# The opening of a one-core kernel: first head's q and k by plain products, in the order in which the data arrive

## The chip, the cores and the metric

The kernel runs on 1 core of a Trainium2 chip, as one program with five engines that run side by side: TensorE (PE, products and transposes, with its weight loads PEld), VectorE (DVE), ScalarE (ACT), GpSimd (POOL) and SyncE (SP), which mostly issues transfers. Engines wait for each other on semaphores; each executes its own instructions in order. The metric is the device time of one execution in microseconds; a run's time is the median of its executions.

## The reference

One inference step of a trunk with two layers, in fp32, over 640 tokens (512 of a sample, 128 of a prompt) of width 1024. Layer 0 mixes tokens by retention with 4 heads, layer 1 by latent attention; a mixture of 16 experts follows each. What matters here is the start of layer 0:

```python
sh1, sc1, g1, sh2, sc2, g2 = ada_params(cond, w_ada[i], b_ada[i])   # silu(cond) @ w_ada + b_ada, in six parts
h = rmsnorm(x, norm1[i]) * (1.0 + sc1) + sh1                        # own sh1, sc1 for prompt and sample
q, k, v, g_f, g_b = jnp.split(h @ w_in, [hk, 2 * hk, 2 * hk + hv, 2 * hk + 2 * hv], axis=-1)
```

So q and k of the first head need all of x (2.6 MB), the shift and the scale (two of the six parts of w_ada, 8 MB) and 2 MB of w_in. After them come v and two gates of the same head (2 MB of weights each), the scan over chunks of 128 tokens, and the other heads.

## The kernel before

Every engine has one function; the order of its work is the order of its code. Weights go through a ring of five slots of 2 MB in `wr` (`ring_full0` to `ring_full4` count their loads); `hT` behind the ring holds the normalised, modulated input, transposed, as 8 slices of 128 features (k) by 640 tokens. PSUM has eight banks.

The opening, in the order of the code:

- SP (L580 to L603) issues seven small vectors, the five tiles of x (`FIRST_TILES`: two of the sample, the prompt, two of the sample), then four chunks of w_ada, 512 columns each (chunks 0 and 1 are the shift, 2 and 3 the scale; `PRE_CHUNK_ORDER` is 0, 2, 1, 3), then the q and k weights of head 0 (L610 to L614), and after a wait for the last chunk's sum the value weights.
- ScalarE makes the decay tables (L1614 to L1626) as soon as the small vectors are in, then silu of the conditioning (L1628) and the squares of x (L1693). POOL makes 1/rms (L819, L820), DVE the normalised tiles (L2000), TensorE transposes them (L980).
- A chunk is a product of silu(cond) with 512 columns of w_ada (`chunk`, L942: four row groups side by side), a copy to `stage` (L1647), four small products that add the row groups and turn the result (`chunk_sum`, L968), and a copy to `mod` (L1651). `PRE_ORDER` takes chunk by chunk, product and sum. After chunks 0 and 2 `mod_half(0)` on DVE (L1961, L1962) has scale and shift of the features 0 to 511, after 1 and 3 `mod_half(1)` those of the rest.
- The modulation is done while the transposes are copied from PSUM to `hT`: ScalarE the features 0 to 511 (`norm_evac`, L1673), DVE the others (`h_evac`, L1990). All of DVE's wait for both halves.
- Then `products(0, 0, 0)`: the q/k product of head 0 over the 512 sample tokens by a scheme of seven products of half-size blocks instead of eight, P1 to P7 (L1092, eight calls each), with sums of blocks of `hT` (`x_sums`, L2093), of weights (L2105 to L2111) and of results (L2114 to L2123) on DVE; between P1 and P2 the prompt's columns by plain products (L1111, 32 calls). `products(0, 1, 1)` does the same for v, with the prompt's rows on L1114. Every product of fp32 operands is two instructions in the trace.

The heads 1 to 3 run the same functions in a loop. A load into a slot is released by a count of TensorE's products that used it last:

```python
                if first:
                    sp.wait_ge(S("st_mm"), prod_no(h, 0, "P3"))
                    load_slice(0, 1, 0, SLOTS_FIRST[0])
```

Of the kernel before, what the change touches and what calls it, by code (L numbers as in the profile page):

```python
# [85 lines left out]
T_BANK = {0: (4, 6, 0, 2, 4), 2: (0, 0, 0, 0, 0)}  # L86
# [37 lines left out]
def swapped(n, i):  # L124

    return int(n == 0 and i in (2, 3))
# [60 lines left out]
def build(nc, a, out):  # L187
    ctx = ExitStack()
    with ctx:
# [218 lines left out]
        xn = [R["y"][:, 0:2048].rearrange("p (b d) -> p b d", b=2), A["xn"].rearrange("p (b d) -> p b d", b=2)]  # L408
        junk = {0: R["v"][:, 0:D], 1: wr[:, 12288:12288 + D], 2: M["xgT"][:, 0:D], 3: wr[:, 16896:16896 + D], 4: M["h2"][:, D:2 * D]}
# [169 lines left out]
        def _(sp):  # L579
# [188 lines left out]
        def _(pool):  # L768
# [13 lines left out]
            for j, (st, base, cm) in enumerate(((1, 0, -1), (-1, 0, 1), (1, 1, 0), (-1, P, 0))):  # L782
# [21 lines left out]
            pool.wait_ge(S("set_a"), 10)  # L804
            mf, mb = mask[:, 0:4, :], mask[:, 4:8, :]
            g.affine_select(out=mf, in_=mf, compare_op=ALU.is_ge, fill=0.0, base=0,
                            pattern=[[0, 4], [1, P]], channel_multiplier=-1).then_inc(S("gset"), 1)
            g.affine_select(out=mb, in_=mb, compare_op=ALU.is_ge, fill=0.0, base=0,
                            pattern=[[0, 4], [-1, P]], channel_multiplier=1).then_inc(S("gset"), 1)

# [105 lines left out]
        def _(pe):  # L916
# [1033 lines left out]
        def _(dve):  # L1950
# [102 lines left out]
            for i in range(4):  # L2053
                normalise(i)
# [570 lines left out]
```

## Time and profile before

| what | us |
|---|---|
| median of 3 runs | 1753.54 (1752.75 to 1754.6) |
| the profiled execution | 1754.49 |
| its span | 1752.9 |
| TensorE busy | 1678.6 |
| VectorE, ScalarE, GpSimd busy | 704.6, 259.7, 184.8 |
| mean granted TensorE clock | 0.989 of 2.4 GHz |

The span is the time from the first to the last instruction of the profiled execution; the rest of its time lies around the program. A busy engine isn't one at its peak: products are pipelined, and their ends are modelled.

### The profile page before, as it was taken

How to read it: one execution, taken by the hardware profiler on the slowest of the kernel's cores; microseconds unless marked ns; L12 is line 12 of the kernel's file. 1: busy time of each engine (PE TensorE's matmuls, PEld its weight loads, DVE VectorE, ACT ScalarE, POOL GpSimd, SP SyncE). 2: the span in 40 equal slices, each digit the busy share in tenths (PEclk: the TensorE clock that was granted, in tenths of full speed). 3: DMA queues.
4: the chain of work that ended last, by engine and by line, in shares of the span. 5: the costliest groups of instructions: out<-in, count | busy, mean ns of one | idle time of the engine just before them, and what ended most of it. 6: DMA issues, size and time to landing. Idle time of an engine off the chain costs nothing.

```text
span 1752.9 us, 17372 instructions
## 1 busy us (share of the span) xinstructions
PE 1678.6 (96%) x6368; PEld 950.4 (54%) x6368; DVE 704.6 (40%) x1195; ACT 259.7 (15%) x554; POOL 184.8 (11%) x280
## 2 busy tenths in 40 slices
PE   4999999999999999999999999899999999999996
PEld 2864474644755456654456444355666665654442
DVE  1425543356333553336573332322333334533324
ACT  5000000000000000000121111132223321111111
POOL 2000100001000110001101222110000000022222
PEclk9999999999999999999999999999999999999998
DMA  8532462014610163102666999850000033579994
GB/s 317 213 144 96 156 227 93 0 48 173 222 48 0 66 242 135 48 0 96 203 253 226 347 344 341 293 167 0 25 9 20 7 78 139 198 240 342 341 344 152
DMA packets 159074, 280.21 MB, mean 160 GB/s; under 512 B 11396, under 2 KB 106392, under 8 KB 153896
## 3 DMA queue, kind: packets, MB, share of 16 engines
q1 hardware_dynamic: 144616, 236.39, 38.5%
q0 software_dynamic: 8960, 32.56, 7.1%
q10 hardware_dynamic: 5440, 10.49, 1.7%
q8 instruction: 36, 0.59, 0.1%
q14 instruction: 22, 0.18, 0.0%
HBM read 246.04 MB, written 33.37 MB: 159 GB/s over the span
## 4 chain that ended last, share of the span: by engine, by line
PE 81%; SPq 10%; DMA 4%; DVE 2%; issue 1%; ACT 0%; POOL 0%; POOLq 0%; DVEq 0%; ACTq 0%
PE banks L1092 11%; PE banks L1168 11%; PE banks L1067 8%; PE banks L1358 6%; SPq L666 5%; PE banks L1490 4%; PE banks L1599 4%; SPq L667 4%; PE banks L1164 3%; PE banks L1236 3%; PE banks L1375 3%; PE banks L1246 2%; PE banks L1224 2%; PE banks L1524 2%; PE banks L1546 2%; PE banks L1525 2%
## 5 line engine op out<-in xcount | busy, mean ns | idle before, releaser
L1358 PE MATMUL banks<-wr,arena 128*128 128x512 f32 x512 | 226.4, 595 | 9.5 <-DMA wr<-in_moe_w_down 8.5
L1168 PE MATMUL banks<-wr 128*128 128x512 f32 x432 | 191.4, 592 | 0.0
L1092 PE MATMUL banks<-wr 128*128 128x256 f32 x768 | 170.9, 381 | 0.0
L1358 PEld LDWEIGHTS banks<-wr,arena 128*128 128x128 f32 x512 | 94.7, 190 | 120.1 <-issue 117.6
L1092 PEld LDWEIGHTS banks<-wr 128*128 128x128 f32 x768 | 146.4, 191 | 23.1 <-issue 3.7
L1067 PE MATMUL banks<-wr,arena 128*128 128x512 f32 x320 | 141.2, 596 | 1.3 <-ACT arena L1706 1.3
L1168 PEld LDWEIGHTS banks<-wr 128*128 128x128 f32 x432 | 80.0, 190 | 91.2 <-issue 91.2
L1375 PE MATMUL banks<-wr,arena 128*128 128x512 f32 x256 | 115.4, 593 | 0.9 <-ACT arena L1822 0.9
L1067 PEld LDWEIGHTS banks<-wr,arena 128*128 128x128 f32 x320 | 59.8, 191 | 71.2 <-issue 70.8
L886 POOL DMA_INDIRECT acc_dram<-arena,put_ids x30 | 60.5, 2016 | 267.7 <-DVE arena L2381 267.7
L2366 DVE SCALAR_TENSOR_TENSOR arena<-banks,slot_w,arena 128x256 f32<-128x256 f32 x32 | 15.5, 484 | 172.7 <-ACT arena L1818 172.7
L2381 DVE TENSOR_TENSOR arena<-banks,arena 128x1024 f32<-128x1024 f32 x32 | 39.2, 1224 | 83.5 <-PE banks L1375 83.5
L1375 PEld LDWEIGHTS banks<-wr,arena 128*128 128x128 f32 x256 | 46.3, 190 | 48.3 <-issue 46.9
L1599 PE MATMUL banks<-wr,arena 128*128 128x512 f32 x160 | 69.6, 593 | 0.0
L836 POOL TENSOR_TENSOR arena<-arena 128x256 f32<-128x256 f32 x32 | 23.3, 733 | 379.5 <-DVE arena L2123 379.5
L2202 DVE BATCH_NORM_STATS2 st<-banks 128x6 f32<-128x512 f32 x40 | 28.0, 699 | 81.6 <-PE banks L1236 64.6
L1236 PE MATMUL banks<-arena 128*128 128x512 f32 x128 | 60.1, 592 | 0.0
L2073 DVE TENSOR_TENSOR arena<-banks,arena 128x512 f32<-128x512 f32 x40 | 27.6, 691 | 78.7 <-PE banks L1067 78.5
L1164 PE MATMUL banks<-wr 128*128 128x512 f32 x128 | 55.7, 593 | 0.0
L1490 PE MATMUL banks<-arena 128*128 128x512 f32 (+1 forms) x192 | 54.5, 434 | 1.1 <-DVE wr L2476 1.1
L1731 ACT ACTIVATE arena<-arena 128x512 f32<-128x512 f32 x24 | 15.1, 629 | 247.0 <-DVE arena L2182 114.1
L2511 DVE TENSOR_REDUCE smx<-banks 128x1 f32<-128x640 f32 (+1 forms) x40 | 28.7, 718 | 52.2 <-PE banks L1525 52.0
(324 smaller groups left out, 2190.9 us busy)
## 6 DMA issues: line engine op xcount, KB each, us to landing
wr<-in_w_ada SPq DMA_DIRECT2D x24, 2048.0 KB, 7.6
wr<-in_moe_w_gate SPq DMA_DIRECT2D x32, 1024.0 KB, 14.2
wr<-in_moe_w_up SPq DMA_DIRECT2D x32, 1024.0 KB, 16.7
wr<-in_moe_w_down SPq DMA_DIRECT2D x32, 1024.0 KB, 16.0
wr<-in_ret_w_in SPq DMA_DIRECT2D x12, 2048.0 KB, 14.2
wr<-in_ret_w_in SPq DMA_DIRECT2D x8, 1024.0 KB, 11.6
wr<-in_ret_w_out SPq DMA_DIRECT2D x4, 2048.0 KB, 7.5
arena<-mod_rows_dram SPq DMA_DIRECT2D x14, 512.0 KB, 7.2
```

Source lines behind the costliest of these rows:

```text
L666: sp.dma_start(gu[:, :, 1, :], w_u[l][e]).then_inc(S(f"w_full{b}"), 16)
L667: sp.dma_start(dn, w_d[l][e]).then_inc(S(f"w_full{b}"), 16)
L886: g.indirect_dma_start(out=acc[l], out_offset=bass.IndirectOffsetOnAxis(ap=put_ids[:, e:e + 1], axis=0), in_=ysb[:, b, :], in_offset=None, ...
L1067: mm = mmul(bank[6 + hf][:], yT[:, t % 2, j, :], ring(slot)[:, j * D + hf * 512:j * D + hf * 512 + 512], start=(j == 0), stop=(j == 3))
L1092: mm = mmul(dst[:, r * 256:r * 256 + 256], lhs, rhs, start=(start and r == 0 and k == 0), stop=(k == 3), skip_group_check=True)
L1164: mm = mmul(dst, hT[:, k, TS:T], ring8(2 + int(tile))[:, k, :], start=(k == 0), stop=(k == KT - 1))
L1168: mm = mmul(dst, X[X_OF[p]][:, k, cols], W[p][:, k, :], start=(k == 0 and p not in ("P2", "P7", "P3")), stop=(k == 3), skip_group_check=True)
L1236: mm = mmul(bank[5][:], qd[:, u % 2, j, :], St[:, r, j, :], start=False, stop=(j == 1))
L1358: mm = mmul(bank[2][:], xgT[:, e.par, k, :], expert_w(e.buf)[0][:, k].rearrange("p g f -> p (g f)"), start=(k == 0), stop=(k == KT - 1))
L1375: mm = mmul(bank[4 + 2 * e.par + hf][:], gactT[:, e.par, j, :], expert_w(e.buf)[1][:, j, hf * 512:hf * 512 + 512], start=(j == 0), stop=(j ...
L1490: mm = mmul(dst, lhs(k), rhs(k), start=(k == 0), stop=(k == nk - 1))
L1599: mm = mmul(bank[4 + hf][:], oTb[:, t % 2, k, :], w_o[:, k, hf * 512:hf * 512 + 512], start=(k == 0), stop=(k == KT - 1))
```

## The change

For head 0 alone, q and k are now computed by plain products (`first_qk`), k slice by k slice: for each of the eight k, four products with the 512 sample columns into banks 4 to 7 and four with the 128 prompt columns into bank 3. ScalarE and DVE copy the five banks out (`first_copies`). The other heads and v keep the scheme of seven products.

The loads go in the order chunk 0, chunk 2, rows 0 to 511 of the q/k weights, chunk 1, chunk 3, rows 512 to 1023. The products of chunks 0 and 2 come in a pair, then their sums; products and sums of chunks 1 and 3 stand behind the k steps 0, 1 and 2. `mod_half` stays; the transposes are copied to `hT` unmodulated (`first_evac`, whole banks of 128x512) and modulated in place afterwards, by DVE for the sample (`modulate`, four instructions of 128x512 a half), by ScalarE for the prompt (`modulate_prompt`).

The tiles of x are issued from ScalarE's queue, at its start. ScalarE squares x first; silu of the conditioning comes between; the decay tables (`decays`) come after the last chunk, and POOL's masking of them after 1/rms. The transposes of the small vectors come behind those of the first tile. The slots of chunks 0, 1 and 3 change; the value weights wait only for chunk 0's product (slot 1), the first gate's weights for the last sum. Counts that follow from all this change too (`evac_no`, and the numbers waited for on `set_a`); for the later layers they stand for the same points. The three idle products are gone.

```diff
-PRE_ORDER = [(kind, c) for c in PRE_CHUNK_ORDER for kind in ("part", "sum")]
+PRE_ORDER = [(kind, c) for pair_of in (PRE_CHUNK_ORDER[:2], PRE_CHUNK_ORDER[2:]) for kind in ("part", "sum") for c in pair_of]
...
-PRE_SLOTS = (2, 3, 4, 1)
+PRE_SLOTS = (1, 2, 4, 3)
...
-            for t in FIRST_TILES:
-                src = a["x_prompt"][0] if t == PT else a["x_sample"][0, ORDER[t] * P:(ORDER[t] + 1) * P, :]
-                sp.dma_start(x[:, t, :], src).then_inc(S(f"x_back{t}"), 16)
-
-            for c in PRE_CHUNK_ORDER:
-                load_chunk(0, c, PRE_SLOTS[c])
+            def load_qk(half):
+
+                rows_of = slice(4 * half, 4 * half + 4)
+                for off, at in ((0, 0), (RH * DK, DK)):
+                    sp.dma_start(ring8(0)[:, rows_of, at:at + DK], w_ret[:, rows_of, off:off + DK])\
+                        .then_inc(S(f"ring_full{4 * half}"), 16)
+
+            for half, pair_of in enumerate(((0, 2), (1, 3))):
+                for c in pair_of:
+                    load_chunk(0, c, PRE_SLOTS[c])
+                if half:
+                    sp.wait_ge(S("proj_done"), PRE_ORDER.index(("part", 2)) + 1)
+                load_qk(half)
 
...
-                for off in (0, RH * DK):
-                    at = off + h * DK
-                    dst = ring8(0)[:, :, 0:DK] if off == 0 else ring8(0)[:, :, DK:2 * DK]
-                    src = w_ret[:, :, at:at + DK] if first else w_ret[:, :, bass.ds(at, DK)]
-                    load(0, dst, src)
+                    for off in (0, RH * DK):
+                        dst = ring8(0)[:, :, 0:DK] if off == 0 else ring8(0)[:, :, DK:2 * DK]
+                        load(0, dst, w_ret[:, :, bass.ds(off + h * DK, DK)])
...
-                    if s == 1 and first:
-                        sp.wait_ge(S("proj_done"), PRE)
+                    if first and s < 3:
+                        sp.wait_ge(S("proj_done"), 1 if s == 1 else PRE)
...
-            pool.wait_ge(S("set_a"), 10)
-            mf, mb = mask[:, 0:4, :], mask[:, 4:8, :]
...
             rstd(0)
+            pool.wait_ge(S("set_a"), 13)
+            mf, mb = mask[:, 0:4, :], mask[:, 4:8, :]
...
-            pe.wait_ge(S("vec_in"), 112)
             pe.wait_ge(S("gset"), 20)
-            tpose(bank[7][:, 0:P], vraw[:], ident[:])
-            tpose(bank[7][:, P:P + 20], vraw2[:], ident[0:20, 0:20]).then_inc(S("rows_T"), 1)
...
                 if j >= 3:
                     pe.wait_ge(S("proj_evac"), j - 2)
+                else:
+                    pe.wait_ge(S("hTa"), 3)
+                    pe.wait_ge(S("hTd"), 3)
...
-                        mm = mmul(bank[j % 4][32 * g:32 * g + 32, :], cond[:, 2 * k:2 * k + 32], ring8(s)[:, k, :],
+                        mm = mmul(bank[j % 3][32 * g:32 * g + 32, :], cond[:, 2 * k:2 * k + 32], ring8(s)[:, k, :],
...
-                    mm = mmul(bank[j % 4][:, 2 * m:2 * m + 2], stage[:, tile_cols(m)], pick2, start=True, stop=True)
+                    mm = mmul(bank[j % 3][:, 2 * m:2 * m + 2], pre_stage[part % 2][:, tile_cols(m)], pick2, start=True, stop=True)
...
-            pe.wait_ge(S("set_a"), 19)
-            pe.wait_ge(S("pick2_set"), 3)
-            pe.wait_ge(S("set_a"), 21)
-            norm_T(0, xn[0], (0, 1))
-            for j, (kind, c) in enumerate(PRE_ORDER):
+            def pre(j):
+
+                kind, c = PRE_ORDER[j]
                 if kind == "part":
                     chunk(j, PRE_SLOTS[c])
                 else:
                     chunk_sum(PRE_ORDER.index(("part", c)), j)
-                if j == 5:
-                    pe.wait_ge(S("proj_evac"), 6)
-                    norm_T(0, xn[0], (2,))
-            pe.wait_ge(S("proj_evac"), PRE)
-            norm_T(0, xn[0], (3, 4))
-            pe.wait_ge(S("hTa"), 3)
-            idle_products(1, 3)
+
+            def first_qk(slot):
+
+                w = ring8(slot)
+                for k in range(KT):
+                    if k % 4 == 0:
+                        pe.wait_ge(S(f"ring_full{k}"), full[k].next(2))
+                    pe.wait_ge(S("hTd"), NT + k + 1)
+                    pe.wait_ge(S("hTa"), NT + k + 1)
+                    for b in range(4):
+                        mm = mmul(bank[4 + b], w[:, k, tile_cols(b)], hT[:, k, 0:TS], start=(k == 0), stop=(k == KT - 1))
+                        if k == KT - 1:
+                            mm.then_inc(S("st_mm"), 1)
+                        mm = mmul(bank[3][:, tile_cols(b)], w[:, k, tile_cols(b)], hT[:, k, TS:T],
+                                  start=(k == 0 and b == 0), stop=(k == KT - 1), skip_group_check=True)
+                        if k == KT - 1:
+                            mm.then_inc(S("st_mm"), 1)
+                    for j in {0: (4,), 1: (5,), 2: (6, 7)}.get(k, ()):
+                        pre(j)
+
+            norm_T(0, xn[0], range(1))
+            pe.wait_ge(S("vec_in"), 112)
+            tpose(bank[7][:, 0:P], vraw[:], ident[:])
+            tpose(bank[7][:, P:P + 20], vraw2[:], ident[0:20, 0:20]).then_inc(S("rows_T"), 1)
+            norm_T(0, xn[0], range(1, 3))
+            pe.wait_ge(S("set_a"), 3)
+            norm_T(0, xn[0], range(3, NT))
+            pe.wait_ge(S("pick2_set"), 3)
+            for j in range(4):
+                pre(j)
...
-                if f:
+                if f == 0:
+                    pe.wait_ge(S("st_d"), h * 32 + 4)
+                elif not isinstance(h, int):
                     pe.wait_ge(S("st_a"), copy_no(h, 0, "C11"))
-                elif not first:
-                    pe.wait_ge(S("st_d"), h * 32 + 4)
                 product("P1", True)
+                if f and isinstance(h, int):
+                    pe.wait_ge(S("st_a"), copy_no(h, 0, "C11"))
...
-                if f == 0 and first:
-                    pe.wait_ge(S("hTa"), 4)
-                    pe.wait_ge(S("hTd"), 3)
...
-                pe.wait_ge(S("ring_full0"), full[0].next(2))
-                products(h, 0, 0)
-                if not first:
+                if first:
+                    first_qk(0)
+                else:
+                    pe.wait_ge(S("ring_full0"), full[0].next(2))
+                    products(h, 0, 0)
...
-            act.wait_ge(S("vec_in"), 112)
-            ch.link(A_(lg[:], lg[:], ACT.Exp))
...
+            for t in FIRST_TILES:
+                src = a["x_prompt"][0] if t == PT else a["x_sample"][0, ORDER[t] * P:(ORDER[t] + 1) * P, :]
+                act.dma_start(x[:, t, :], src).then_inc(S(f"x_back{t}"), 16)
+            def decays():
+
+                act.wait_ge(S("vec_in"), 112)
+                ch.link(A_(lg[:], lg[:], ACT.Exp))
...
-                A_(stage[:], bank[n % 4], ACT.Copy).then_inc(S("proj_evac"), 1)
+                A_(pre_stage[n % 2], bank[n % 3], ACT.Copy).then_inc(S("proj_evac"), 1)
...
-            for i, t in enumerate(FIRST_TILES):
+            def first_square(i):
+
+                t = FIRST_TILES[i]
                 act.wait_ge(S(f"x_back{t}"), 16)
                 if i:
                     act.wait_ge(S("sq"), i)
                 A_(junk[0], x[:, t, :], ACT.Square, accum_out=ss[:, t:t + 1]).then_inc(S("sq"), 1)
+
+            def first_evac(i):
+
+                act.wait_ge(S("tr"), i + 1)
+                A_(hT[:, 0:4, tile_cols(FIRST_TILES[i])], bank[T_BANK[0][i]].rearrange("p (k n) -> p k n", k=4), ACT.Copy)\
+                    .then_inc(S("hTa"), 1)
+
+            def modulate_prompt(half):
+
+                act.wait_ge(S("modA"), half + 1)
+                act.wait_ge(S("hTa"), NT)
+                act.wait_ge(S("hTd"), NT)
+                for k in range(4 * half, 4 * half + 4):
+                    A_(hT[:, k, TS:T], hT[:, k, TS:T], ACT.Identity, scale=a1[:, 0, k, 1:2], bias=mod[:, 0, k, 1:2])\
+                        .then_inc(S("hTa"), 1)
+
+            for i in range(3):
+                first_square(i)
+            first_evac(0)
+            first_square(3)
+            act.wait_ge(S("rows_T"), 1)
+            A_(cond[:, 0:16].rearrange("p (k c) -> p c k", c=2), bank[7][:, 112:128].rearrange("p (c k) -> p c k", c=2), ACT.Silu)\
+                .then_inc(S("set_a"), 1)
+            A_(vt1[:], bank[7][:, 0:P], ACT.Copy).then_inc(S("set_a"), 1)
+            A_(vt2[:], bank[7][:, P:P + 20], ACT.Copy).then_inc(S("set_a"), 1)
+            first_evac(1)
+            first_square(4)
+            for i in range(2, NT):
+                first_evac(i)
             for j, (kind, c) in enumerate(PRE_ORDER):
                 if kind == "part":
                     chunk_stage(j)
                 else:
                     chunk_evac(c, j)
-                for i in {3: (0,), 5: (1,), 7: (2, 3, 4)}.get(j, ()):
-                    norm_evac(0, 0, i)
+                if j % 4 == 3:
+                    modulate_prompt(j // 4)
+            decays()
...
+            def first_copies():
+
+                for b in range(2):
+                    act.wait_ge(S("st_mm"), 2 * b + 1)
+                    A_(qk4[:, 0, b, 0:TS], bank[4 + b], ACT.Copy).then_inc(S("st_a"), 1)
+                act.wait_ge(S("st_mm"), 8)
+                A_(qk4[:, :, :, TS:T], bank[3].rearrange("p (c j n) -> p c j n", c=2, j=2), ACT.Copy).then_inc(S("st_a"), 1)
...
-                product_copies(h, 0)
                 if first:
-                    act.wait_ge(S("set_a"), 10)
-                    act.wait_ge(S("set_a"), 18)
+                    first_copies()
...
-            for i in range(4):
+            def first_evac(i):
+
+                dve.wait_ge(S("tr"), i + 1)
+                v.tensor_copy(hT[:, 4:8, tile_cols(FIRST_TILES[i])], bank[T_BANK[0][i] + 1].rearrange("p (k n) -> p k n", k=4))\
+                    .then_inc(S("hTd"), 1)
+
+            def modulate(half):
+
+                dve.wait_ge(S("modA"), half + 1)
+                dve.wait_ge(S("hTa"), NT)
+                dve.wait_ge(S("hTd"), NT)
+                for k in range(4 * half, 4 * half + 4):
+                    v.tensor_scalar(hT[:, k, 0:TS], hT[:, k, 0:TS], a1[:, 0, k, 0:1], mod[:, 0, k, 0:1], ALU.mult, ALU.add)\
+                        .then_inc(S("hTd"), 1)
+
+            normalise(0)
+            for i in range(1, NT):
                 normalise(i)
-            dve.wait_ge(S("set_a"), 21)
+                first_evac(i - 1)
+            first_evac(NT - 1)
+            dve.wait_ge(S("set_a"), 3)
             dve.wait_ge(S("proj_evac"), 4)
             mod_half(0)
-            normalise(4)
+            modulate(0)
             dve.wait_ge(S("proj_evac"), PRE)
             mod_half(1)
-            for i in range(NT):
-                h_evac(0, 0, i)
+            modulate(1)
...
-                        dve.wait_ge(S("hTa"), NT)
-                        dve.wait_ge(S("hTd"), NT)
+                        dve.wait_ge(S("hTa"), NT + KT)
+                        dve.wait_ge(S("hTd"), NT + KT)
...
+            def first_copies():
+
+                dve.sem_inc(S("st_d"), len(ADDS) - 2)
+                for b in range(2, 4):
+                    dve.wait_ge(S("st_mm"), 2 * b + 1)
+                    v.tensor_copy(qk4[:, 1, b - 2, 0:TS], bank[4 + b]).then_inc(S("st_d"), 1)
...
-                product_sums(h, 0, 0)
-                if not first:
+                if first:
+                    first_copies()
+                else:
+                    product_sums(h, 0, 0)
```

## Rows read from the trace of the kernel before

**Rows 1.** The page: TensorE's busy time, and the chain's shares by engine
```profile
PE 1678.6 (96%) x6368; PEld 950.4 (54%) x6368; DVE 704.6 (40%) x1195; ACT 259.7 (15%) x554; POOL 184.8 (11%) x280
...
PE 81%; SPq 10%; DMA 4%; DVE 2%; issue 1%; ACT 0%; POOL 0%; POOLq 0%; DVEq 0%; ACTq 0%
```

**Rows 2.** Chain in order of time, 0 to 130 us: start, length, what
```profile
15.06 19.94 DMA wr<-in_w_ada
...
35.13 3.60 PE banks L942 x16
...
39.50 1.04 PE banks L968 x8
...
46.19 4.77 PE banks L1092 x16
50.96 7.14 PE banks L1111 x64
58.10 24.18 PE banks L1092 x112
82.28 6.87 PE banks L1114 x16
```

**Rows 3.** Timeline of SP's queue: start us, us issuing, line, what, count
```profile
3.71 0.90 SPq L600 DMA_DIRECT2D x<-in_x_sample  x2
...
6.86 2.87 SPq L589 DMA_DIRECT2D wr<-in_w_ada  x1
...
78.86 0.37 SPq L589 DMA_DIRECT2D wr<-in_w_ada  x1
```

**Rows 4.** DMA issues at 3.7 and 6.9 us; last column us to landing
```profile
x<-in_x_sample SPq DMA_DIRECT2D x1, 512.0 KB, 4.2
...
wr<-in_w_ada SPq DMA_DIRECT2D x1, 2048.0 KB, 17.1
```

**Rows 5.** Windows: busy us of each engine, granted clock, DMA share, GB/s
```profile
10.00:15.00 5.00, 0.00 (x0) 0.00 (x0) 0.00 (x0) 4.97 (x16) 1.22 (x2) 1.00 1.03 406
...
21.20:23.90 2.70, 2.03 (x17) 0.44 (x16) 0.75 (x1) 0.59 (x1) 0.96 (x1) 1.00 1.05 388
...
31.50:35.10 3.60, 2.12 (x16) 1.83 (x16) 0.40 (x1) 2.13 (x6) 0.00 (x0) 1.00 1.06 376
35.10:38.80 3.70, 3.56 (x16) 0.69 (x16) 0.35 (x1) 0.04 (x1) 0.00 (x0) 0.54 1.10 348
...
43.00:45.90 2.90, 2.90 (x14) 2.90 (x15) 2.90 (x10) 1.49 (x5) 0.00 (x0) 0.50 1.03 380
45.90:50.80 4.90, 4.90 (x19) 4.10 (x18) 4.76 (x10) 0.55 (x2) 0.00 (x0) 0.71 1.05 396
```

**Rows 6.** Timeline of ScalarE, first 15 us: start us, us, line, what, count
```profile
0.94 1.28 ACT L1614 ACT_TABLE_LOAD   x1 [0.94 <-PEq L2608]
...
8.26 2.44 ACT L1624 ACTIVATE arena<-arena,lg 128x128 f32<-128x128 f32 x8
...
14.65 1.07 ACT L1693 ACTIVATE arena<-x 128x1024 f32<-128x1024 f32 x1
```

**Rows 7.** Timeline, 16 to 53 us; first row from tile wr: min/median/max ns
```profile
L1990 DVE TENSOR_SCALAR wr<-banks,a,mod x20: 400/402/411, 41.5 to 47.5; 128x128 f32<-128x128 f32 x20
...
16.77 0.75 DVE L2000 TENSOR_SCALAR arena<-x,rs 128x1024 f32<-128x1024 f32 x1 [12.24 <-POOL rs L820]
...
24.94 1.92 PE L942 MATMUL banks<-wr,cond 128*32 128x512 f32 x16
...
33.49 1.10 PE L980 MATMUL banks<-ident,arena 128*128 128x128 f32 x8 [0.27 <-ACT mod L1651]
...
40.77 0.37 DVE L1961 TENSOR_TENSOR mod<-mod,vt 128x8 f32<-128x8 f32 x2 [5.33 <-ACT mod L1651]
...
44.94 1.50 ACT L1673 ACTIVATE wr<-banks,mod,a 128x128 f32<-128x128 f32 x4 [1.41 <-PE banks L980]
...
48.02 4.75 DVE L2093 TENSOR_TENSOR wr<-wr 128x1024 f32<-128x1024 f32 x4
```

More of the change, by code:

```diff
@@ L85 @@
 RAW_BANK = (4, 2)
[L86 removed]
+T_BANK = {0: (4, 2, 0, 6, 4), 2: (0, 0, 0, 0, 0)}
 R_BANK = (2, 6)
@@ L121, in gate_copy, with evac_no @@
     return h * 18 + (7 + GCOPIES.index(name))
-def swapped(n, i):
-    return int(n == 0 and i in (2, 3))
+def evac_no(n, t):
+    return n * NT + t + (KT + 1 if n else 1)
 def slices_done(h):
@@ L822, in _ @@
             rstd(0)
+            pool.wait_ge(S("set_a"), 13)
+            mf, mb = mask[:, 0:4, :], mask[:, 4:8, :]
+            g.affine_select(out=mf, in_=mf, compare_op=ALU.is_ge, fill=0.0, base=0,
+                            pattern=[[0, 4], [1, P]], channel_multiplier=-1).then_inc(S("gset"), 1)
+            g.affine_select(out=mb, in_=mb, compare_op=ALU.is_ge, fill=0.0, base=0,
+                            pattern=[[0, 4], [-1, P]], channel_multiplier=1).then_inc(S("gset"), 1)
             def head(h, per):
@@ L1000, in router @@
                 n = 2 * l + 1
-                pe.wait_ge(S("hTa"), n * NT + t + 1)
-                pe.wait_ge(S("hTd"), n * NT + t + 1)
+                pe.wait_ge(S("hTa"), evac_no(n, t))
+                pe.wait_ge(S("hTd"), evac_no(n, t))
                 if t:
@@ L1080, in products @@
             def products(h, f, slot):
-                first = isinstance(h, int)
                 B = w_blocks(f, slot)
@@ L1118, in products @@
                 product("P2", False)
-                if f == 0 and not first:
+                if f == 0:
                     pe.wait_ge(S("ada_act"), h * 2 + 2)
@@ L1612, in _ @@
             ch = Chain(act, S("act_step"))
-            act.wait_ge(S("vec_in"), 112)
-            ch.link(A_(lg[:], lg[:], ACT.Exp))
-            ch.link(A_(lg[:], lg[:], ACT.Copy, scale=-1.0))
-            act.wait_ge(S("gset"), 20)
-            A_(cdec[:], lg[:], ACT.Exp, scale=float(P)).then_inc(S("set_a"), 1)
-            for r in range(2):
-                ch.link(A_(lgk[:, 4 * r:4 * r + 4], lg[:, 4 * r:4 * r + 4], ACT.Copy, scale=pf[:, r:r + 1]))
-            A_(kdec[:], lgk[:], ACT.Exp).then_inc(S("set_a"), 1)
@@ L1621, in _ @@
-            for r in range(2):
-                ch.link(A_(dist[:, r, :], dist[:, r, :], ACT.Relu))
-            for c in range(8):
-                A_(mask[:, c, :], dist[:, c // 4, :], ACT.Exp, scale=lg[:, c:c + 1]).then_inc(S("set_a"), 1)
-            for c in range(8):
-                A_(qdec[:, c, :], dist[:, 2 + c // 4, :], ACT.Exp, scale=lg[:, c:c + 1]).then_inc(S("set_a"), 1)
-            act.wait_ge(S("rows_T"), 1)
-            A_(cond[:, 0:16].rearrange("p (k c) -> p c k", c=2), bank[7][:, 112:128].rearrange("p (c k) -> p c k", c=2), ACT.Silu)\
-                .then_inc(S("set_a"), 1)
@@ L1630, in _ @@
-            A_(vt1[:], bank[7][:, 0:P], ACT.Copy).then_inc(S("set_a"), 1)
-            A_(vt2[:], bank[7][:, P:P + 20], ACT.Copy).then_inc(S("set_a"), 1)
+            for t in FIRST_TILES:
[4 more added lines that the diff above has]
+                ch.link(A_(lg[:], lg[:], ACT.Exp))
+                ch.link(A_(lg[:], lg[:], ACT.Copy, scale=-1.0))
+                act.wait_ge(S("gset"), 20)
+                A_(cdec[:], lg[:], ACT.Exp, scale=float(P)).then_inc(S("set_a"), 1)
+                for r in range(2):
+                    ch.link(A_(lgk[:, 4 * r:4 * r + 4], lg[:, 4 * r:4 * r + 4], ACT.Copy, scale=pf[:, r:r + 1]))
+                A_(kdec[:], lgk[:], ACT.Exp).then_inc(S("set_a"), 1)
+                for r in range(2):
+                    ch.link(A_(dist[:, r, :], dist[:, r, :], ACT.Relu))
+                for c in range(8):
+                    A_(mask[:, c, :], dist[:, c // 4, :], ACT.Exp, scale=lg[:, c:c + 1]).then_inc(S("set_a"), 1)
+                for c in range(8):
+                    A_(qdec[:, c, :], dist[:, 2 + c // 4, :], ACT.Exp, scale=lg[:, c:c + 1]).then_inc(S("set_a"), 1)
```

36 lines of the change are left out of this document (18 added, 18 removed).

## The prediction, made before the changed kernel was run

> **What bounds the kernel now.** I read the page first. TensorE is busy for 96% of the span and carries 81% of the chain that ended last [rows 1], so a change is worth what it takes off TensorE's path. The diff touches only what happens before the first head's value projection, and the chain in order of time says what holds the end there [rows 2]. The reader is to see three stretches in it. Until 35.00 us the chain is SP's issues and the transfers of the four w_ada chunks; the last one lands at 15.06 + 19.94 = 35.00. From 35.13 to 46.19 it is preparation: a chunk product (3.60 us, nearly twice its usual length), its copy and sums, the modulation, transposes, idle products. From 46.19 on it is products without a gap: P1 (4.77), the prompt columns (7.14), then 112 instructions of L1092 in 24.18 us, 0.216 each. Only 96 of those belong to q and k; the last 16 are the value projection's P1. So the q/k product ends at 82.28 - 16 x 0.216 = 78.8 us. SP's wait for it agrees: the issue that it releases is at 78.86 [rows 3]. This is the mark to compare: **the value projection starts at 78.8 us**.
>
> Behind the mark nothing has a clock time of its own: TensorE's counters release the loads of the first head (the one at 78.86 too), and I found no other clock in the code. A mark that comes earlier by some amount moves the end by that amount.
>
> **The stream of weights.** SP issues the first x tile at 3.71 and chunk 2 at 6.86 [rows 3]; they land 4.2 and 17.1 us later [rows 4], at 7.9 and 24.0. From 24.0 to 35.0 two chunks come, 5.5 us each, and the DMA engines are full, at 376 to 406 GB/s until chunk 3 is nearly in [rows 5]: the opening is bound by bytes. The q/k weights come last, and no product of q/k runs before every chunk is through.
>
> The change alters two things here. The x tiles go out from ScalarE's queue, whose first instruction ran at 0.94 [rows 6]; the seven small loads that precede them on SP now go beside them. The lead is at most 3.71 - 0.94 = 2.77 us, less 1.28 if the table load (same row) still stands ahead of the issues, and nothing if the two queues slow each other. And half the q/k weights come after two chunks. With 5.5 us a chunk and the full lead: chunk 0 at 15.7, chunk 2 at 21.2, the first q/k half at 24.0, chunk 1 at 29.4, chunk 3 at 34.9, the second half at 37.6, the value weights at 43. Bounds for chunk 2: 21.2 and 24.0. I take 21.9, between the two cases of the table load: only queues that slow each other would cost the whole lead, and one queue alone already fills the engines.
>
> **Up to the first product.** Before, ScalarE's first square waits until 14.65 although its tile landed at 7.9: the exponentials of the decays are ahead of it [rows 6]. After, it follows the data. If x and chunk 0 share the engines evenly, the last tile lands with chunk 0 at 15.7. From a square's start to its normalise take 16.77 - 14.65 = 2.1, the normalise 0.75, eight transposes 1.1 [rows 6, 7]: 19.7, some 20.0 with the semaphores. The first chunk product takes 1.9 [rows 7], to 22.0; chunk 2 is there. Its product ends at 23.9. Now the sums of both in a row, 2 x 1.04 [rows 2], to 26.0 (the second copy, under 0.8 between product and sums there, lies beside the first sum). The evacuation takes 40.77 - 40.54 = 0.2 and the three small DVE operations 0.6, up to 26.8 [rows 2, 7]. Then the first modulated 128x512 slice on DVE, a form that the trace lacks: between 0.40 (128x128) and 0.75 (128x1024) [rows 7]; I take 0.5, nearer the short form. ScalarE's prompt slice, 1.50 for four, runs beside it. So the first q/k product starts at 27.4 instead of 46.19.
>
> **The product itself.** Per k it has four 128x512 and four 128x128 products, each of two instructions. L1114 gives 6.87/16 = 0.429 for the first form, L1111 7.14/64 = 0.112 for the second [rows 2]: 4 x 2 x (0.429 + 0.112) = 4.33 per k, 34.6 for eight. The seven products of 16 instructions at 0.216 with the prompt columns make 7 x 3.45 + 7.14 = 31.3, so dropping the seven-product scheme loses 3.3 us of TensorE time; it is inside the 34.6. Between the k steps stand two chunk products (2 x 1.92) and two sums (2 x 1.04): 5.9. Together 40.5 us, and 27.4 + 40.5 = 67.9.
>
> Covers: chunk 1 is needed at 31.7 and lands at 29.4; chunk 3 at 38.0 and 34.9; the second weight half at about 50 and 37.6; the second modulation is issued one k step (4.33) before its use and needs about 1.8. The thinnest is chunk 1, 2.3 us: if it is later, the rest comes onto the path. The decays on ScalarE (two runs of eight exponentials, 2.44 each, a table load, some small ones), POOL's masking and DVE's sums S1 to S4 (4.75) [rows 6, 7] move behind the second modulation, about 47 to 60 us, under the last k steps; DVE is needed again at 67 and the masks after the value projection, near 101. A further table load, for the gates' silu, falls under that projection. SP's wait before the second weight half holds the value weights behind it: passed at 24, needed at 68. The gate weights wait for the last sum as before, some 5 us later, and have until 101. The four copies at the end lie under the value projection's P1, 3.45.
>
> **The clock** is the unknown term. It was granted in full up to 35 us, at 0.54 in 35.1 to 38.8, 0.50 in 43.0 to 45.9 and 0.71 in 45.9 to 50.8 [rows 5], that is 1.2 GHz for the product of chunk 3 (3.60 instead of 1.92) and at the start of P1 (4.77 instead of 3.45), each time after small products and waits. After the change the same kind of stretch lies at 24 to 27.4. Bounds: 0, and 6.8 (both early chunk products at half speed, 3.4; the first 6.8 us of q/k, 3.4). I take 2.6: the half-speed stretch around P1 is at least 5.7 us long (43.0 to 48.7, which the mean of 0.71 gives); begun between 26.0, when TensorE runs dry, and 27.4, such a one reaches 4.3 to 5.7 us into the product and costs half of that.
>
> The Trainium skill speaks against the start of this sum: by "TensorE: Matmul & The Clock Gate", Part 1, the throttled state is the default and only sustained activity releases it. The trace disagrees there: the first chunk products ran at 1.00 after 10 us of idling [rows 5, 7]. By the rule they would cost 3.4 more, which is the rival of half speed below.
>
> **The sum.** Value projection at 67.9 + 2.6 = 70.5 against 78.8: 8.3 us less. The profiled execution took 1754.49 us, for a span of 1752.9; that gives 1746.2. The median of the runs, 1753.54, lies 0.95 lower, and against it I predict **1745.2 us**.
>
> **Rivals.**
> *Half speed longer* (0.13): the early chunk products run at 1.2 GHz and the clock comes back only well inside q/k, the whole 6.8. For: sparse work before it, and half speed at just this point before. Against: full clock up to 35 us. Gain 8.3 - 4.2 = 4.1, 1749.4 us.
> *No clock loss and the full lead* (0.12): 2.6 and 0.7 more, perhaps 0.5 from x tiles that come sooner; gain 12, 1741.5 us.
> *Given back later* (0.06): the end is set by transfers that don't move. For: SP's queue has 10% and DMA 4% of the chain [rows 1]. Against: every such load waits for a TensorE counter. Then no change, 1753.5 us.
> *Slower* (0.05): the chunk products and sums between the k steps keep letting the clock fall, so that q/k runs at 1.2 GHz most of the way. Each us so costs 0.5; the gain is gone when some 16 us more than I assumed run so, that is if half speed lasts to about 49 us; up to 70 us the time would be 1764. For: a fall followed on the stretch 31.5 to 35.1, 2.12 busy of 3.60 [rows 5]. Against: these pieces are 1 to 2 us each between 4.33 us of dense products.
>
> **The numbers.** The forecast holds 0.64, with 5.5 to 11 us of gain (1742.5 to 1748). The range reaches to the half-speed and the full-lead rivals: 1741 to 1750. A measurement of this kernel can tell about 0.2%, 3.5 us, from no change: faster 0.88 (forecast, full lead and most of half speed), same 0.07 (given back, rest of half speed), slower 0.05.
>
> **What would show it.** The first x tile lands near 5 us, chunk 2 at 21 to 22; the first 128x512 product of q/k starts at 26 to 29; the chunk products and sums between k steps wait for no DMA; the products there take 0.43 us each after at most 6 us; the value projection starts near 70; from there every line takes as long as before. Wrong would be: a DMA wait ahead of chunk 1's product; half speed beyond 35 us; a wait for DVE or ScalarE between the last k step and the value projection's prompt columns; a gap before the attention products because the masks are late.

## The result, and the profile after

The changed kernel takes **1758.88 us**, median of 7 runs (1750.10 to 1759.39); the kernel before beside it takes 1753.04. The ratio is 1.0025, 95% interval 1.0013 to 1.0036: some 4 us slower, where 8.3 us less was forecast. One of the seven runs of before (2548.15) was disturbed and is left out of the ratio. The profiled execution took 1757.12 us, for a span of 1755.5.

**The opening went nearly as forecast.** The chain in order of time, after (start, length, what):

```profile
4.38 18.12 DMA wr<-in_w_ada
22.64 3.20 PE banks L947 x16
25.84 2.26 PE banks L973 x16
...
29.00 0.56 DVE wr L2132
29.64 1.74 PE banks L1046 x2
...
35.90 1.85 PE banks L947 x16
...
42.28 1.85 PE banks L947 x16
...
48.65 1.68 PE banks L973 x16
...
72.07 3.46 PE banks L1117 x16
```

Chunk 2 lands at 4.38 + 18.12 = 22.50, the first q/k product runs at 29.64 (forecast 27.4), no chunk product between the k steps waits for a transfer, and the value projection starts at **72.07**, against 78.8 before [rows 2]: 6.75 us sooner, where 8.3 was said. I call this distance to the kernel before the lead. It stands unchanged at every piece of the chain through heads 0 and 1, up to 431 us.

**Then it is lost in the loop over heads, whose code the diff doesn't alter.** VectorE's timeline at the start of the pass for head 2, after (start, length, what, idle time before it):

```profile
442.98 1.23 DVE L2189 TENSOR_TENSOR wr<-wr 128x1024 f32<-128x1024 f32 x1 [6.83 <-PE banks L1135]
447.39 1.22 DVE L2191 TENSOR_TENSOR arena<-wr 128x1024 f32<-128x1024 f32 x1 [3.18 <-issue]
448.54 1.22 DVE L2192 TENSOR_TENSOR wr<-wr 128x1024 f32<-128x1024 f32 x1
449.67 1.22 DVE L2195 TENSOR_TENSOR wr<-arena,wr 128x1024 f32<-128x1024 f32 x1
```

and in the kernel before:

```profile
449.73 1.22 DVE L2105 TENSOR_TENSOR wr<-wr 128x1024 f32<-128x1024 f32 x1 [6.83 <-PE banks L1111]
450.98 1.23 DVE L2107 TENSOR_TENSOR arena<-wr 128x1024 f32<-128x1024 f32 x1
```

These are two of the sums of weights, T1 and T2. Before, T2 follows at once; after, VectorE idles 3.18 us in front of it, and "issue" says that nothing which the profile follows held it. TensorE needs T2 for P6, the third of the seven products. Its timeline there, after:

```profile
442.78 3.62 PE L1117 MATMUL banks<-wr 128*128 128x256 f32 x16
448.67 5.41 PE L1117 MATMUL banks<-wr,arena 128*128 128x256 f32 x16 [2.27 <-DVE arena L2191]
453.92 13.98 PE L1117 MATMUL banks<-wr 128*128 128x256 f32 x64
```

TensorE waits 2.27 us, and the product behind the wait takes 5.41 instead of 3.62, 1.79 more. The windows of that stretch (columns as in [rows 5]) show the clock:

```profile
445.00:450.00 5.00, 2.73 (x13) 2.07 (x12) 2.61 (x3) 0.60 (x1) 0.00 (x0) 0.98 0.77 280
450.00:455.00 5.00, 5.00 (x18) 4.12 (x17) 1.58 (x2) 0.00 (x0) 0.00 (x0) 0.68 0.54 184
```

0.68 granted behind the wait, part of the time the lower level of 1.2 GHz. Together 4.1 us. The transposes that follow the product show what is left, after and before:

```profile
467.73 1.04 PE L1079 MATMUL banks<-ident,arena 128*128 128x128 f32 x8
```

```profile
470.25 1.04 PE L1053 MATMUL banks<-ident,arena 128*128 128x128 f32 x8
```

The lead falls from 6.75 to 2.52 us in this pass. In the pass for head 3 T2 is 3.04 us late, TensorE waits 2.12, and the lead falls to 0.13. There it stays until the loop's end at 850 us. What the kernel loses behind that, another 2.8 us, is taken up with the experiments.

**What holds VectorE.** The profile page's list of DMA queues has two for instructions. Before (packets, MB, share):

```profile
q8 instruction: 36, 0.59, 0.1%
q14 instruction: 22, 0.18, 0.0%
```

After:

```profile
q8 instruction: 36, 0.59, 0.1%
q14 instruction: 32, 0.26, 0.0%
```

Queue 14 brings blocks of 8,192 bytes, 22 of them before. After, ten packets come on top. The same view for 432 to 850 us alone, where the passes for heads 2 and 3 lie, has no row for queue 14 before, and this one after:

```profile
q14 instruction: 10, 0.08, 0.1%
```

Five of them lie between 432 and 640 us: two at 436 to 443, as the loop branches back, and two at 443 to 456, around the idle time. VectorE's loop has 263 instructions in both kernels, waits and branches included; T1, its second, is the 210th that the trace records of VectorE before and the 190th after, since `first_evac`, `modulate` and `first_copies` are fewer than what they replace. So the loop, unchanged, lies 20 instructions earlier in the stream of blocks. The Trainium skill has a rule for this, in "Runtime: NRT & Kernel Launch", Instruction fetch mechanics: a taken branch whose target is no longer among the blocks held makes the engine wait for a fetch. The trace agrees with that: from the branch to the loop's first instruction VectorE takes 0.36 and 0.32 us before (head 2, head 3), and 6.03 and 5.85 after. The block that the Trainium skill states there (16 KiB) is here seen on queue 8 alone, and queue 14 brings half of it. This first wait is nearly free: it ends at 442.30, and TensorE lets T1 go at 442.96 anyway. The second one, in front of T2, is the one that costs.

### The profile page after: what moved, and what is told of

The parts are those of the page before. It is cut to its first block, busy times and chain, and to the rows that moved or that the text cites. A ratio compares the mean times of both kernels' runs of the same rounds, so it can differ in the third digit from the quotient of the medians.

```text
span 1755.5 us, 17250 instructions
## 1 busy us (share of the span) xinstructions
PE 1684.6 (96%) x6314; PEld 943.0 (54%) x6314; DVE 698.9 (40%) x1181; ACT 261.0 (15%) x549; POOL 182.9 (10%) x280
## 4 chain that ended last, share of the span: by engine, by line
PE 81%; SPq 9%; DMA 5%; DVE 3%; issue 2%; ACT 0%; POOL 0%; POOLq 0%; ACTq 0%; DVEq 0%
PE banks L1192 11%; PE banks L1117 9%; PE banks L1093 7%; PE banks L1384 6%; SPq L672 5%; PE banks L1516 4%; PE banks L1625 4%; SPq L673 3%; PE banks L1188 3%; PE banks L1262 3%; PE banks L1401 3%; PE banks L1272 2%; PE banks L1250 2%; PE banks L1550 2%; PE banks L1572 2%; PE banks L1551 2%
## 5 line engine op out<-in xcount | busy, mean ns | idle before, releaser
L1384 PEld LDWEIGHTS banks<-wr,arena 128*128 128x128 f32 x512 | 94.8, 190 | 120.3 <-issue 117.5
L1117 PE MATMUL banks<-wr 128*128 128x256 f32 x672 | 148.5, 379 | 0.0
L1117 PEld LDWEIGHTS banks<-wr 128*128 128x128 f32 x672 | 127.4, 190 | 20.0 <-issue 3.6
L1192 PEld LDWEIGHTS banks<-wr 128*128 128x128 f32 x432 | 80.2, 191 | 91.1 <-issue 91.1
L1093 PEld LDWEIGHTS banks<-wr,arena 128*128 128x128 f32 x320 | 60.1, 192 | 72.4 <-issue 71.6
L1401 PEld LDWEIGHTS banks<-wr,arena 128*128 128x128 f32 x256 | 46.4, 191 | 48.2 <-issue 46.8
L1625 PEld LDWEIGHTS banks<-wr,arena 128*128 128x128 f32 x160 | 30.1, 190 | 36.0 <-issue 36.0
```

The costliest lines, as they stand in the source:

```text
L1093: mm = mmul(bank[6 + hf][:], yT[:, t % 2, j, :], ring(slot)[:, j * D + hf * 512:j * D + hf * 512 + 512], start=(j == 0), stop=(j == 3))
L1117: mm = mmul(dst[:, r * 256:r * 256 + 256], lhs, rhs, start=(start and r == 0 and k == 0), stop=(k == 3), skip_group_check=True)
L1192: mm = mmul(dst, X[X_OF[p]][:, k, cols], W[p][:, k, :], start=(k == 0 and p not in ("P2", "P7", "P3")), stop=(k == 3), skip_group_check=True)
L1384: mm = mmul(bank[2][:], xgT[:, e.par, k, :], expert_w(e.buf)[0][:, k].rearrange("p g f -> p (g f)"), start=(k == 0), stop=(k == KT - 1))
L1401: mm = mmul(bank[4 + 2 * e.par + hf][:], gactT[:, e.par, j, :], expert_w(e.buf)[1][:, j, hf * 512:hf * 512 + 512], start=(j == 0), stop=(j ...
L1625: mm = mmul(bank[4 + hf][:], oTb[:, t % 2, k, :], w_o[:, k, hf * 512:hf * 512 + 512], start=(k == 0), stop=(k == KT - 1))
```

## The experiments

**Theory A:** VectorE's loop now lies so that each pass fetches its instructions anew, and T2 waits for a block. **Theory B:** the new order of the work gives the time back in some other way. Ratios are to the kernel before, timed on the same chip.

**e1_pad4.** Four increments of a semaphore that nothing waits for on VectorE, behind its first three instructions:

```diff
+            for _ in range(4):
+                alone(dve)
```

> The changed kernel with four semaphore increments more on VectorE ahead of the first tile; nothing else differs. Theory A (refetched loop): the changed kernel has 20 VectorE instructions fewer ahead of the loop over heads, so that the loop's 263 instructions begin two or three instructions before the end of a fetched block (8,192 bytes, one packet of the instruction queue) and reach into four blocks; every pass fetches five packets again. Four instructions more move the start into the next block: no instruction packet between 432 and 850 us, VectorE's T2 follows T1 without the idle 3.2 us, the head start of 6.75 us at head 0's value projection reaches the end: 1745.5 to 1747.5 us, a ratio of 0.996 to the kernel before. Theory B (the time is given back by the new order of the work: transfers that meet other transfers, or a wait in the products): four increments of 0.06 us change nothing, 1757 to 1759 us and a ratio of 1.0025.

Measured: **1745.52 us against 1752.79, ratio 0.9964 (0.9950 to 0.9978)**. VectorE at the same place:

```profile
441.27 1.23 DVE L2191 TENSOR_TENSOR wr<-wr 128x1024 f32<-128x1024 f32 x1 [6.83 <-PE banks L1135]
442.53 1.23 DVE L2193 TENSOR_TENSOR arena<-wr 128x1024 f32<-128x1024 f32 x1
```

T2 follows T1, queue 14 has 22 packets, and the chain's lead is the same at 708 us as at the value projection. The two profiled executions lie 12.1 us apart (1757.12 and 1745.04). The loop is 6.6 of them, what the change loses in its two passes. The value projection starts 1.7 us sooner here, at 70.36, because the second chunk product ran at full clock (1.92 us, not 3.20). Some 3.8 us lie behind 850 us, 3.1 of them at 1,503 to 1,556 us, where the granted clock was 0.94 in the change and 0.97 in e1.

**e2_pad1.** The same with one increment.

> The changed kernel with one semaphore increment more on VectorE at the same place. Theory A: the loop still begins one or two instructions ahead of the block's end and still reaches into four blocks, so ten instruction packets remain in the two later passes and the time stays at 1757 to 1759 us. A variant A2, in which any displacement of the loop cures it, gives 1746 us. Theory B: 1757 to 1759 us too.

Measured: 1757.44 us, ratio 1.0030 (1.0020 to 1.0039); 32 packets; T2 comes 3.83 and 3.47 us late. So not any displacement cures it.

**e3_before_pad108.** The kernel before, with 108 increments at that place. If an instruction takes 64 bytes, a block holds 128, and 210 + 108 = 190 + 128 puts T1 one block further than in the changed kernel.

> The kernel before, unchanged in its order of work, with 108 semaphore increments on VectorE ahead of the first tile (at about 0.06 us each some 6.5 us, while VectorE waits for the first tile until 16.77 us): its loop over heads then begins exactly one block later than in the changed kernel, at the same place within a block. Theory A: the two later passes fetch their five packets again, T2 stands 3 us behind T1, and the kernel takes 6 to 9 us more, 1759 to 1762 us, a ratio of 1.0035 to 1.005. Theory B: 1753 us, a ratio of 1.000.

Measured: 1763.77 us (1754.75 to 1765.88), ratio 1.0059 (1.0045 to 1.0073). Its VectorE:

```profile
448.36 1.23 DVE L2107 TENSOR_TENSOR wr<-wr 128x1024 f32<-128x1024 f32 x1 [6.82 <-PE banks L1111]
452.68 1.22 DVE L2109 TENSOR_TENSOR arena<-wr 128x1024 f32<-128x1024 f32 x1 [3.09 <-issue]
```

The idle time of the changed kernel appears in the kernel before, at the same sum, with ten packets on queue 14 between 432 and 850 us. The increments cost nothing themselves: the first normalise starts at 16.90, against 16.77 [rows 7]. Theory B, which needs the new order of the work, falls. This profiled execution was the fastest of the six; its two passes lose 5.0 us.

**e8_pad125 and e9_pad118.** If blocks of 128 are what counts, 263 instructions reach into four of them when one to six stand ahead of the first border, and into three otherwise. T1 is the loop's second instruction and T2 its fourth. A border between them with both no increment and one puts three instructions of the loop ahead of the border in the changed kernel and two in e2. So 125 increments (six ahead) and 118 (thirteen ahead) were put on either side of the limit:

```diff
             mod_half(1)
             modulate(1)
+            for _ in range(125):
+                alone(dve)
```

> The changed kernel with 125 semaphore increments on VectorE, this time behind the second modulation (near 45 us, about 7 us of work where VectorE has nothing else to do until head 0's q/k product ends). The loop over heads then begins three instructions earlier within a block of 128 than in the changed kernel, five or six before its end. If blocks of 128 instructions are what counts and the loop's 263 reach into four of them when it begins one to six before an end, the five fetches a pass remain, about ten instruction packets more than in the kernel before between 430 and 870 us, and the idle time no longer stands ahead of T2 but one or two instructions later (T2's successor, L2192 or L2195 in the changed kernel's numbering): 1756 to 1762 us. If any large displacement cures it, 1745 to 1748 us.

> The same with 118 increments: the loop begins twelve or thirteen instructions before a block's end, so 263 reach into three blocks. By the same count there are no fetches in the passes, and no idle time of VectorE ahead of T2 or its successors: 1744.5 to 1748 us. Only seven increments less than in the kernel beside it. If it is not the count of blocks, both take the same time.

Measured: with 125, 1746.78 us (ratio 0.9970, 0.9958 to 0.9982) and 32 packets; with 118, 1748.52 us (0.9970, 0.9957 to 0.9984) and 22. The fetches come and go as the count of blocks says, but the time doesn't follow them: with 125 it is close to e1's. With 125:

```profile
441.88 1.22 DVE L2191 TENSOR_TENSOR wr<-wr 128x1024 f32<-128x1024 f32 x1 [7.11 <-PE banks L1135]
443.14 1.22 DVE L2193 TENSOR_TENSOR arena<-wr 128x1024 f32<-128x1024 f32 x1
444.28 1.22 DVE L2194 TENSOR_TENSOR wr<-wr 128x1024 f32<-128x1024 f32 x1
447.01 1.23 DVE L2197 TENSOR_TENSOR wr<-arena,wr 128x1024 f32<-128x1024 f32 x1 [1.51 <-issue]
```

The idle time has moved two sums on, as expected, to one that TensorE needs later. In TensorE's waits of 430 to 700 us (line, what it waited for, us in total, times, longest) the changed kernel has this row, and e8 has none like it:

```profile
PE banks L1117 <- DVE arena L2191: 4.4, 2, 2.3
```

So my expectation of e8's time was wrong, and theory A needs a second half: a fetch costs only where its wait lands in front of something due. T2 has little slack: before, it is done at 452.21 and P6 starts at 452.98, 0.77 later.

```profile
452.98 3.62 PE L1092 MATMUL banks<-wr,arena 128*128 128x256 f32 x16
```

3.18 - 0.77 = 2.4 us is what TensorE should wait, and it waited 2.27.

The single instructions and packets of the trace tie the wait to the fetch. Counted with the waits and register operations, the first late instruction behind the loop's start is the fourth in the change and e3 (T2), the third in e2 and the seventh in e8: the first behind the border in each, by blocks of 128. In all eight passes (two in each of the four runs) it starts 5.05 to 5.16 us after the loop's first instruction, and 1.55 to 1.57 us after the third packet of the pass has landed on queue 14.

**e4_pad4_warm.** The clock term of the prediction by itself: e1 with products into a free bank where TensorE idles.

```diff
             for j in range(4):
                 pre(j)
+                idle_products(3, {0: 9, 3: 5}.get(j, 0))
```

> The changed kernel with the four increments and, on TensorE, nine 128-column products into a free bank behind the first chunk product and five behind the second chunk's sums, where TensorE idled 2.83 and 1.57 us. In the changed kernel the granted clock is 0.58 in the chunk product behind the first of these gaps (3.20 us, where the first took 1.92) and 0.56 in the first 3.9 us of the q/k products. If the gaps let the clock fall, it stays at 1.00: 1.3 us less on the second chunk product, and 1.7 us less on the first q/k products, so the value projection of head 0 begins 2 to 3 us sooner (69 to 70 us against 72.07) and under theory A the end with it: 1743 to 1744.5 us. If the clock falls for another reason, 1746 us as with the four increments alone; if the products come too late and stand in front of the real ones, up to 1 us more.

Measured: 1745.82 us, ratio 0.9966 (0.9952 to 0.9979), no better than e1. The windows show why (28.1 is just behind the start of q/k, at 27.82):

```profile
25.80:28.10 2.30, 1.96 (x16) 1.80 (x16) 1.42 (x6) 1.10 (x4) 0.00 (x0) 0.97 1.05 386
28.10:29.60 1.50, 1.50 (x3) 0.46 (x3) 0.99 (x3) 0.73 (x2) 0.00 (x0) 0.50 1.05 386
29.60:33.50 3.90, 3.90 (x13) 2.26 (x12) 0.00 (x0) 0.00 (x0) 0.00 (x0) 0.77 1.05 390
```

With the gaps filled q/k still starts at 1.2 GHz, as long as in e1 (0.50 and 0.76 in the same windows). So small products in the gap in front of it don't keep the clock there; what takes it, no run shows.

**e5 to e7, each undoing one part on top of e1.** e5 takes the chunks one by one again, e6 puts `decays()` ahead of the first square again, e7 puts all chunk products and sums ahead of q/k:

```diff
 e5: -PRE_ORDER = [... for pair_of in (...) for kind in ("part", "sum") for c in pair_of]
     +PRE_ORDER = [(kind, c) for c in PRE_CHUNK_ORDER for kind in ("part", "sum")]
     -                    for j in {0: (4,), 1: (5,), 2: (6, 7)}.get(k, ()):
     +                    for j in {0: (4,), 1: (5, 6), 2: (7,)}.get(k, ()):
 e6: +            decays()
                  for i in range(3):
                      first_square(i)
 e7: -            for j in range(4):
     +            for j in range(PRE):
                      pre(j)
```

> The changed kernel with the four increments; the pairing of the chunk slices alone is undone: product, sum, product, sum, and behind the k steps chunk 1's product after k = 0, its sum and chunk 3's product after k = 1, chunk 3's sum after k = 2. With the pairs, TensorE idles 2.85 us before chunk 2's product, and both sums (1.05 and 1.03 us) come behind it. If that wait is for chunk 2's bytes alone, the first sum now fits into it (the copy takes about 0.8 us), and the first q/k product and the value projection come 1.0 us sooner: about 26.9 and 69.2 us, 1744.5 us at the end. If the pairing saved a wait for the copy between product and sum (up to 0.8 us), that wait now stands behind chunk 2's product and the two cancel: 70 us and 1745.5.

> The changed kernel with the four increments; ScalarE's new order alone is undone: the decay tables come ahead of the first square again (TensorE's and VectorE's waits for the conditioning count to 21 for that). The first square then starts near 14 to 15 us instead of 5.2, the last of five (1.07 each) ends near 21, its normalise, transposes and copies put the first chunk product at 23 to 24.5 us instead of 17.8; chunk 2 is there by then, so both products, both sums and the modulation put the first q/k product at 30 to 32 us instead of 27.9. The value projection comes 2 to 4 us later than with the four increments alone, 72.5 to 74.5 us, and so does the end: 1747.5 to 1749.5 us. If the bytes alone set the opening, no change.

> The changed kernel with the four increments; the interleaving alone is undone: all four chunks' products and sums stand ahead of the q/k product, which is otherwise as it is. The last chunk should land at 35 to 37 us (5.4 us a chunk behind 22.5 plus 2.7 for half the q/k weights); its product, copy and sum take until 39.5 to 41, and 34.6 us of q/k products from there with 1 to 2 us of half clock put the value projection at 75 to 77 us instead of 70.2: 5 to 7 us lost, 1750.5 to 1752.5 us at the end. If the time goes elsewhere than into waiting for the last chunks, the mark moves by less than 3 us.

Measured: e5 1746.95 us (0.9961, 0.9946 to 0.9976), e6 1757.22 (1.0015, 1.0005 to 1.0025), e7 1752.95 (0.9995, 0.9984 to 1.0006). In e5 the first sum does fit into the wait for chunk 2 (20.53 to 21.55), but in its profile chunk 2's product and the sum behind it ran at half speed (3.64 and 1.84 us) and the copy stands between them, so the value projection starts at 73.52: the pairing decides nothing that these runs can tell. e6 missed its expectation by far, 81.43 instead of 72.5 to 74.5: with the decays ahead, the first square starts at 17.34 (5.22 after the change), and the squares, a table load of 1.28 and the copies then alternate on ScalarE, so the last tile is transposed at 31.3. The decays wait here for their own small vector until 10.64, where before they started at 6.24; the expectation's 14 to 15 us goes by the old start. So e6 prices the order under the new loads, not the old order as it was. e7 starts the value projection at 81.68: the last chunk lands at 37.24, and its product and the sums run at half speed (3.64 and 3.50).

**Does the lead reach the end?** Each profiled execution against that of before (1754.49 us), in us: at head 0's value projection (78.83 before), at a normalisation on VectorE near the loop's end (803.79 before), what was lost between the two, and at the end:

| kernel | value projection | at 804 us | lost in between | end |
|---|---|---|---|---|
| e1 | -8.5 | -8.5 | 0.0 | -9.5 |
| e4 | -8.6 | -8.6 | 0.0 | -8.8 |
| e5 | -5.3 | -5.3 | 0.0 | -4.9 |
| e6 | +2.6 | +2.6 | 0.0 | +2.7 |
| e7 | +2.9 | +2.9 | 0.0 | +5.3 |
| e8 | -8.1 | -8.1 | 0.0 | -4.8 |
| e9 | -7.0 | -7.0 | 0.0 | -6.7 |
| the change | -6.8 | -0.1 | **6.6** | +2.6 |
| e2 | -7.0 | +2.5 | **9.5** | +2.5 |
| e3 | -1.4 | +3.6 | **5.0** | +0.3 |

Where T2 is on time, the lead goes through the loop unchanged, in both directions. Where it is late, 2.4 to 5.0 us go in each pass, and nothing is lost outside the two passes. Behind 804 us every execution wins or loses something, from 3.3 us won (e3) to 3.3 lost (e8), with late passes and without; the 2.8 that the change loses there lie within that. The medians differ by more than the traces explain: e3 lies 11.0 us above before, and its trace has 5.0 in the loop; the change lies 13.4 us above e1, and its trace has 6.6 there and 1.7 in the opening.

## Why the prediction was wrong

The step that failed is the second paragraph's: "A mark that comes earlier by some amount moves the end by that amount." Its ground, "Behind the mark nothing has a clock time of its own", looked at data, semaphores and loads, and missed the instruction stream. That has no clock time either, but it has a place: removing 20 instructions ahead of a loop moves the loop against the blocks in which it is fetched. In this place it cost 4.2 and 2.4 us in two passes, 6.6 of the 6.75 us of lead. e1 and e3 show it from both sides: with the loop moved on, the changed kernel takes 1745.5 us and keeps its lead through the loop; with the loop moved to the same place, the kernel before takes 11 us more, of which its trace shows 5.0 in the two passes. That e1's 1745.5 comes so near to the 1745.2 forecast is in part luck: its lead was 8.5 where 8.3 was said, but the parts of the opening missed both ways, as follows.

Point by point:

- *The stream of weights, chunk 2 at 21.9*: 22.50; right within its bounds. ScalarE's table load starts at 3.65, behind the issues of x, so these had the full lead, and SP issued chunk 2 at 4.38, behind its seven small issues and chunk 0's, 2.5 us sooner than before. It landed only 1.5 us sooner than the 24.0 of before.
- *First q/k product at 27.4*: 29.64. The 2.24 us are the chunk product at half speed (3.20 instead of 1.92), chunk 2 some 0.6 later, and 0.3 in sums and slices. In e1, with that product at 1.92, it is 27.94. The path was not the one forecast: x went through sooner, the first chunk product started at 17.89 instead of 20.0, and TensorE then waited 2.83 us for chunk 2's bytes, which the forecast had there in time. That the second chunk product started at 22.64, near the 22.0 of the forecast, is luck.
- *The product, 40.5 plus 2.6 for the clock*: 72.07 - 29.64 = 42.4. So the plain product cost what was worked out, and half speed at its start 1.9.
- *Value projection at 70.5*: 72.07, and 70.36 in e1. The second chunk product ran at half speed in five of eight profiles (the change, e2, e5, e7, e9; not e1, e4, e8; in e6 both chunk products run in a row). The rival of half speed had both early chunk products so, and here it is one; whether it happens is a matter of the single run. The first started at full clock in all of these eight. In the kernel before, 3.6 us of transposes, at 1.00 as well, lie between the 10 us of idling and the first chunk product; the prediction doesn't name them.
- *"x tiles", ScalarE's order, data order*: the opening's gain hangs on two parts above all, ScalarE's order (11 us at the value projection, e6) and the interleaving (11 us in e7's profile, some 6 in the medians, each against before on its own chip). The prediction's path held both, without a price for each.
- *Given back later (0.06)*: this is the place where it came out, by another mechanism: not transfers of data that don't move, but fetches of instructions. The rival *Slower* has the sign of the result, but not its cause: the chunk products between the k steps took 1.85 us each, at full clock.
- *"from there every line takes as long as before"*: this named sign is what the trace broke, at L2191.

What stays open: the third packet of a pass starts 3.1 to 3.3 us after the loop's first instruction, though its transfer takes 0.4 us. Whether it waits behind the weights, which move at 406 GB/s in 441 to 445 us, or in the fetch itself, no run separates. Nor does any run explain what the executions win and lose behind 804 us, or the part of the medians that the passes don't cover.

## What to carry to other kernels

When an edit adds or removes instructions ahead of a loop, count the loop's instructions on each engine and look at the profile page's instruction queues: more packets than before can mean that a loop is fetched anew in each pass. They alone needn't cost anything, as e8 shows. A wait put down to "issue" at the head of a loop, on one engine, at the same instruction in each pass, is the sign. Here it was cured by four instructions of no effect ahead of the loop (1758.9 to 1745.5 us, 6.6 of that in the loop by the traces), and in e8 by putting the border in front of an instruction that nobody waits for; before a change is dropped for a loss far from its own code, try it at another place in the stream.

## What the runs showed of the hardware

- Queue 14 fetches 8,192 bytes a packet, and VectorE's loop behaves as if that were 128 instructions (e3, e8, e9); queue 8 brings 16,384. In the two later passes the loop of 263 instructions cost no fetch where it lies in three blocks by that count (before, e1, e9), and five a pass where it lies in four (the change, e2, e3, e8).
- An instruction behind such a border started 5.05 to 5.16 us after the loop's first one and 1.55 to 1.57 us after the third packet of the pass had landed, in eight passes of eight.
- A late VectorE instruction cost TensorE twice: 2.27 us of wait, and 1.79 us at a lower granted clock (0.68) in the product behind it. In the next pass nearly the same wait (2.12 us) cost almost no clock: that product took 3.72 us.
- Filling TensorE's idle time ahead of q/k with small products left the fall to 1.2 GHz at its start in place (0.50 in e1 and e4 alike), although the clock was at 0.97 until then.
